# One up stage of a four-layer transformer: the high weights meet the features' high and low parts in a single matmul of 512 columns

## The chip, the cores and the metric

The kernel runs on one NeuronCore of a Trainium2 chip. The metric is device microseconds of one execution. The reader will meet five engines: TensorE (PE in the rows; its weight loads are PEld), VectorE (DVE), ScalarE (ACT), GpSimd (POOL) and SyncE (SP), which here only issues DMAs. Each engine works through its own program in order and waits on semaphores that the others raise.

## The reference

The reference is two small transformer blocks of two layers each, for 256 tokens of 1024 features. Every layer is a mixer (attention or a recurrence) and a feed-forward part. The change lies in the feed-forward part of the very last layer (`2.1` in the kernel), which works on the 256 latent tokens alone:

```python
def conv_ffn(h, w_up, conv_w, conv_b, w_down):        # D_FF = 2816
    u = h @ w_up                                      # [256, 1024] @ [1024, 5632]
    u = depthwise_conv(u, conv_w, width 3, along the tokens) + conv_b
    gate, val = jnp.split(u, 2, axis=-1)
    return (jax.nn.silu(gate) * val) @ w_down
```

All of it is float32. TensorE multiplies in the narrower format fp32r here, so each operand is split into a high part (the value rounded to fp32r) and a low part (what is left), and a product is the sum of high x high, low x high and high x low.

## The kernel before

The weights come from HBM as slots of 1 MB, three of which are in SBUF at once (`SLOTS = 3`). A slot is two halves. For each half ScalarE writes the high part (`ahead`, L336; four buffers, `HIGHS = 4`) and GpSimd then the low part over the raw weights (`lows_G`, L343). SyncE issues the next transfer into a slot when TensorE has read both of its halves (L2790).

The up stage runs over 22 rounds (`FC`), one for each 128 columns of the hidden layer. A round has two halves of weights, u = 0 (gate) and u = 1 (value), and TensorE (`up_T`) does for each of them eight products, k = 0 to 7, over the 1024 features: 48 matmuls of 256 columns in a round, three for each product (`product`, L349 to L351), all into the first 256 columns of a PSUM bank. Round f uses banks 2 (f mod 4) and 2 (f mod 4) + 1, so it waits until VectorE is done with round f - 4 (step "low").

What follows a round, in the order in which each engine's program has it:

- ScalarE (`up_A`): the high part of the first half of round f + 2 (a wait for its transfer and for the buffer), then the wait for the matmuls of round f, then the middle tap of the convolution with its bias for u = 0 and 1 (L1472, "mid", PSUM to SBUF), the high part of the second half of round f + 2, SiLU of the gate (L1476), and, when VectorE has formed the product, the high part of the hidden values (L1478).
- VectorE (`up_V_both`): for each u the two outer taps (L1510, L1513; they read the bank and add to what ScalarE wrote), then the low part of the hidden values of round f - 1 (`up_low_V`, L1483), then SiLU times value (L1521).
- GpSimd: the low parts of the two halves of round f + 2.

The down stage (`down_T`) starts behind four small matmuls for the gate rows (`gates_T`, L1674) and a wait for the low part of round 20, as it takes over banks 0 and 1 first. That low part stands in VectorE's round 21, so it follows the matmuls of round 21. The down stage has 22 halves; for each one TensorE does 12 matmuls of 512 columns with the hidden values as one operand.

Nothing plans this order: it is written out in the loops. Each wait names the step of another engine that it needs.

Of the kernel before, what the change touches and what calls it, by code (L numbers as in the profile page):

```python
# [7 lines left out]
ALU = mybir.AluOpType  # L8
ACT = mybir.ActivationFunctionType
F32 = mybir.dt.float32  # L10
F32R = mybir.dt.float32r
# [4 lines left out]
KT = D // P  # L16
# [85 lines left out]
def program(nc, io, out, known, noted, debug=None):  # L102
    with ExitStack() as ctx:
# [4 lines left out]
        def sb(name, width, dtype=F32, over=None):  # L108
            at = used[0] if over is None else over
            if over is None:  # L110
                used[0] += -(-width // 8) * 8
            return nc.alloc_sbuf_tensor_at(name, [P, width], dtype, offset=base + 4 * at)
# [7 lines left out]
        ring_high = sb("weights_high", HIGHS * HALF, F32R)  # L120
        x_t = sb("x_tokens", TT * D)
        nt_at = used[0]
        nt_high = sb("normed_features_high", KT * 512, F32R)
        nt_low = sb("normed_features_low", KT * 512, F32R)
        m_rows = sb("minus_M_rows", 1024, F32, nt_at)
        att_rows_a = sb("attention_rows", 2048, F32, nt_at + KT * 512)
        att_rows_b = sb("attention_turned", 1024, F32, nt_at + 1024)
# [5 lines left out]
        qkt = sb("qk_features", 7168)  # L133
# [46 lines left out]
        def done(*step):  # L180

            return known.get(step, 0)
# [4 lines left out]

        ident = const("ident")
        xt = x_t[:, :].rearrange("p (t d) -> p t d", t=TT)
        nTh = nt_high[:, :].rearrange("p (k t) -> p k t", k=KT)  # L190
        nTl = nt_low[:, :].rearrange("p (k t) -> p k t", k=KT)
        wslot = ring[:, :].rearrange("p (s n) -> p s n", s=SLOTS)
        wlow = ring_low[:, :].rearrange("p (s n) -> p s n", s=SLOTS)
        whigh = ring_high[:, :].rearrange("p (s n) -> p s n", s=HIGHS)
# [151 lines left out]
        def product(T, out_, left, right, first, last):  # L346

            (lh, ll), (rh, rl) = left, right
            T.eng.matmul(out_, lh, rh, start=first, stop=False)  # L349
            T.eng.matmul(out_, ll, rh, start=False, stop=False)  # L350
            return T.eng.matmul(out_, lh, rl, start=False, stop=last)  # L351
# [1065 lines left out]
        def up_bank(ph, f, u, n):  # L1417

            return psum[f % 4][:, u * n:(u + 1) * n] if ph in WITH_ADA else psum[2 * (f % 4) + u][:, 0:n]

        def up_T(T, ph, lo, n, ada, normed):
            tile = 0
            T.eng.wait_ge(vector_done, done("V", normed, "features", 0))
            for f in range(FC):
                if f >= 4:
                    T.eng.wait_ge(vector_done, done("V", ph, "low", f - 4))
                if f == 0:
                    both = [take_half(T) for u in range(2)]
                    for k in range(KT):
                        T.eng.wait_ge(vector_done, done("V", normed, "low", k))  # L1430
                        for u, (wh, wl, m) in enumerate(both):
                            i = product(T, up_bank(ph, f, u, n), (wh[:, k, :], wl[:, k, :]), (nTh[:, k, lo:lo + n], nTl[:, k, lo:lo + n]),
                                        k == 0 and (u == 0 or ph not in WITH_ADA), k == KT - 1 and (u == 1 or ph not in WITH_ADA))
                            if k == KT - 1:
                                half_read(T, i, m)
                        if normed in WIDE_FRONTS and k < 4:
                            wide_turn_T(T, normed, k + 4)
                for u in range(2 if f > 0 else 0):
                    wh, wl, m = take_half(T)
                    for k in range(KT):  # L1440
                        i = product(T, up_bank(ph, f, u, n), (wh[:, k, :], wl[:, k, :]), (nTh[:, k, lo:lo + n], nTl[:, k, lo:lo + n]), k == 0, k == KT - 1)
                    half_read(T, i, m)
                T.note(("T", ph, "up", f))
                for _ in range(ADA_AFTER[f] if ada else 0):
                    ada_tile_T(T, ph, tile, 1 if ph == WITH_ADA[1] else 0)
                    tile += 1
# [14 lines left out]
        def up_A(A, ph, n, taps, both):  # L1461
            mid, bias = taps
            m0 = first_half[ph]
            ahead(A, m0 + HIGHS)
            for f in range(FC):

                ahead(A, m0 + 2 * f + 1 + HIGHS)
                A.eng.wait_ge(tensor_done, done("T", ph, "up", f))
                if f >= 2:
                    A.eng.wait_ge(vector_done, done("V", ph, "product", f - 2))  # L1470
                for u in range(2 if both else 1):
                    A.eng.activation(cbuf(f, u, n), up_bank(ph, f, u, n), ACT.Identity,  # L1472
                                     scale=mid(u, f), bias=bias(u, f)).then_inc(scalar_done, A.one(("A", ph, "mid", f, u)))
                ahead(A, m0 + 2 * f + 2 + HIGHS)
                A.eng.wait_ge(vector_done, done("V", ph, "conv", f))
                A.eng.activation(up_bank(ph, f, 0, n) if both else cbuf(f, 2, n), cbuf(f, 0, n), ACT.Silu).then_inc(scalar_done, A.one(("A", ph, "silu", f)))  # L1476
                A.eng.wait_ge(vector_done, done("V", ph, "product", f))
                A.eng.activation(hidh(f, n), up_hidden(ph, f, n), ACT.Copy).then_inc(scalar_done, A.one(("A", ph, "high", f)))  # L1478
# [23 lines left out]

        def up_V_both(V, ph, n, tap):
            for f in range(FC):
                for u in range(2):
                    V.eng.wait_ge(scalar_done, done("A", ph, "mid", f, u))
                    g = up_bank(ph, f, u, n).rearrange("p (s t) -> p s t", t=SEQ)
                    c = cbuf(f, u, n).rearrange("p (s t) -> p s t", t=SEQ)
                    V.eng.wait_ge(vector_done, V.n)
                    V.eng.scalar_tensor_tensor(out=c[:, :, 1:], in0=g[:, :, 0:SEQ - 1], scalar=tap(u, 0, f),  # L1510
                                                      in1=c[:, :, 1:], op0=ALU.mult, op1=ALU.add).then_inc(vector_done, V.one())
                    V.eng.wait_ge(vector_done, V.n)
                    V.eng.scalar_tensor_tensor(out=c[:, :, 0:SEQ - 1], in0=g[:, :, 1:], scalar=tap(u, 2, f),  # L1513
                                                      in1=c[:, :, 0:SEQ - 1], op0=ALU.mult, op1=ALU.add).then_inc(vector_done, V.one())
                    if u == 0:
                        V.note(("V", ph, "conv", f))
                if f >= 1:
                    up_low_V(V, ph, f - 1, n)
                V.eng.wait_ge(scalar_done, done("A", ph, "silu", f))
                V.eng.wait_ge(vector_done, V.n)  # L1520
                V.eng.tensor_tensor(up_hidden(ph, f, n), cbuf(f, 1, n), up_bank(ph, f, 0, n), ALU.mult).then_inc(vector_done, V.one(("V", ph, "product", f)))  # L1521
            V.eng.wait_ge(vector_done, V.n)
            up_low_V(V, ph, FC - 1, n)
# [1332 lines left out]
```

## Time and profile before

| what | value |
|---|---|
| three timed runs | 1927.30, 1928.31, 1928.49 us; median 1928.31 |
| span of the profiled execution | 1926.7 us, first to last instruction; the page gives no other time for it |
| TensorE busy in that span | 1815.9 us, 94% |
| mean granted TensorE clock | 0.977 of full speed |
| first matmul of the last up stage, first matmul of the last down stage | 1726.30 us, 1857.17 us |

A timed run is thus 0.6 to 1.8 us longer than this span. A row of the timeline has the start in us from the span's beginning, the duration in us, engine and line, the operation, what it writes and reads, and in brackets the idle time in front of it and what ended it. "x2" joins two instructions of one kind. Consecutive matmuls overlap, so what TensorE needs for one is read from start to start, not from the duration in the row; the same holds for ScalarE and VectorE, where a row can begin slightly before the one ahead of it has ended.

### The profile page before, as it was taken

To read this page: it belongs to the slowest core of one execution; us is meant where nothing else is said; L and a number is where in the kernel's file an instruction comes from. 1 tells how busy PE (TensorE), PEld (TensorE's weight loads), DVE (VectorE), ACT (ScalarE), POOL (GpSimd) and SP (SyncE) were. 2 spreads that over 40 slices of the span, in tenths; PEclk is the share of its full clock that TensorE was granted. 3 is DMA by queue.
4 is the path that set the end of the run, shared out by engine and by line. 5 is a ranking of instruction groups with operands and counts; after the bars stand their busy time and mean duration, and the time that the engine had idled before them with its cause. 6 is when DMAs were issued, how large, how long until landed. Compare 5 with 4: busy or idle time off the path is not lost.

```text
span 1926.7 us, 26697 instructions
## 1 busy us (share of the span) xinstructions
PE 1815.9 (94%) x10640; PEld 1484.0 (77%) x10640; DVE 710.5 (37%) x1596; ACT 878.3 (46%) x1566; POOL 937.7 (49%) x408
## 2 busy tenths in 40 slices
PE   8999999999699999989899999999999898899998
PEld 6668887877588878878555688888878876679986
DVE  3433222145333234382356343434301353344421
ACT  4655444346554434433334444444322354556653
POOL 5645666775257657442102224444444251138876
PEclk9999999999899999999999899999999999999999
DMA  7337997443189964322000023433322440136654
GB/s 264 99 99 242 306 305 255 161 161 122 44 257 305 303 228 170 103 79 79 32 1 1 14 75 88 109 88 102 95 77 99 99 128 26 44 88 186 186 164 142
DMA packets 257438, 261.43 MB, mean 136 GB/s; under 512 B 11147, under 2 KB 201843, under 8 KB 251043
## 3 DMA queue, kind: packets, MB, share of 16 engines
q1 hardware_dynamic: 257027, 259.14, 42.8%
q8 instruction: 85, 1.39, 0.3%
q10 hardware_dynamic: 288, 0.59, 0.1%
q14 instruction: 38, 0.31, 0.1%
HBM read 258.66 MB, written 1.05 MB: 135 GB/s over the span
## 4 chain that ended last, share of the span: by engine, by line
PE 80%; DVE 6%; ACT 6%; DMA 4%; issue 2%; POOL 1%; ACTq 0%; DVEq 0%
PE bank L349 22%; PE bank L350 21%; PE bank L351 21%; PE bank L1613 2%; PE bank L1232 2%; ACT weights_high L336 1%; ACT work L1350 1%; PE bank L1202 1%; PE bank L1957 1%; DMA work<-in_ada_w 1%; PE bank L416 1%; DVE work L1311 1%; PE bank L564 1%; PE bank L1257 1%; PE bank L923 1%
## 5 line engine op out<-in xcount | busy, mean ns | idle before, releaser
L343 POOL TENSOR_TENSOR weights_low<-weights,weights_high 128x1024 fp32r<-128x1024 f32 (+1 forms) x388 | 918.7, 2384 | 853.8 <-ACT weights_high L336 853.4
L336 ACT ACTIVATE weights_high<-weights 128x1024 fp32r<-128x1024 f32 (+1 forms) x388 | 401.9, 1046 | 469.8 <-PE bank L351 139.9
L349 PE MATMUL bank<-normed_features_high,weights_high 128*128 128x256 f32 (+1 forms) x1408 | 441.0, 313 | 1.0 <-DVE normed_features_low L476 0.4
L350 PE MATMUL bank<-normed_features_high,weights_low 128*128 128x256 f32 (+1 forms) x1408 | 435.6, 309 | 0.0
L351 PE MATMUL bank<-normed_features_low,weights_high 128*128 128x256 f32 (+1 forms) x1408 | 435.5, 309 | 0.0
L349 PEld LDWEIGHTS bank<-normed_features_high,weights_high 128*128 128x128 f32 x1408 | 268.3, 191 | 51.3 <-issue 36.2
L349 PE MATMUL bank<-weights_high,normed_features_high 128*128 128x512 f32 (+4 forms) x752 | 290.1, 386 | 13.4 <-DVE big L727 5.4
L351 PEld LDWEIGHTS bank<-normed_features_low,weights_high 128*128 128x128 f32 x1408 | 268.4, 191 | 13.8
L350 PEld LDWEIGHTS bank<-normed_features_high,weights_low 128*128 128x128 f32 x1408 | 268.5, 191 | 13.7
L351 PE MATMUL bank<-weights_low,normed_features_high 128*128 128x512 f32 (+4 forms) x752 | 275.3, 366 | 0.0
L350 PE MATMUL bank<-weights_high,normed_features_low 128*128 128x512 f32 (+4 forms) x752 | 274.9, 366 | 0.0
L349 PEld LDWEIGHTS bank<-weights_high,normed_features_high 128*128 128x128 f32 x752 | 145.7, 194 | 47.5 <-issue 15.9
L349 PE MATMUL bank<-weights_high,hidden_high 128*128 128x512 f32 x440 | 175.4, 399 | 4.1 <-DVE hidden_low_narrow L1483 2.6
L351 PE MATMUL bank<-weights_low,hidden_high 128*128 128x512 f32 x440 | 173.0, 393 | 0.0
L351 PEld LDWEIGHTS bank<-weights_low,normed_features_high 128*128 128x128 f32 x752 | 145.1, 193 | 21.7
L350 PEld LDWEIGHTS bank<-weights_high,normed_features_low 128*128 128x128 f32 x752 | 146.0, 194 | 17.4
L1492 DVE SCALAR_TENSOR_TENSOR qk_features<-bank,convcol,qk_features 128x255 f32<-128x255 f32 x88 | 42.4, 482 | 208.2 <-ACT qk_features L1472 206.6
L349 PEld LDWEIGHTS bank<-weights_high,hidden_high 128*128 128x128 f32 x440 | 83.9, 191 | 29.1 <-DVE hidden_low_narrow L1483 3.4
L350 PE MATMUL bank<-weights_high,hidden_low_narrow 128*128 128x512 f32 x264 | 104.5, 396 | 0.0
L351 PEld LDWEIGHTS bank<-weights_low,hidden_high 128*128 128x128 f32 x440 | 83.7, 190 | 18.2
L748 DVE TENSOR_TENSOR bank<-bank,gate_rows 128x512 f32<-128x512 f32 x20 | 13.9, 696 | 209.6 <-PE bank L351 209.6
L1478 ACT ACTIVATE hidden_high<-bank 128x256 fp32r<-128x256 f32 (+1 forms) x88 | 38.6, 438 | 114.3 <-DVE bank L1521 80.9
(324 smaller groups left out, 2111.0 us busy)
## 6 DMA issues: line engine op xcount, KB each, us to landing
work<-in_ada_w SPq DMA_DIRECT2D x48, 1024.0 KB, 8.3
weights<-in_ffn_w_up SPq DMA_DIRECT2D x44, 1024.0 KB, 6.2
weights<-in_ffn_up SPq DMA_DIRECT2D x44, 1024.0 KB, 6.0
weights<-in_ffn_w_down SPq DMA_DIRECT2D x20, 1024.0 KB, 5.1
weights<-in_ffn_down SPq DMA_DIRECT2D x20, 1024.0 KB, 5.0
weights<-in_diff_w_qkv SPq DMA_DIRECT2D x12, 1024.0 KB, 5.2
weights<-in_hyb_w_in SPq DMA_DIRECT2D x11, 1024.0 KB, 5.4
weights<-in_odd_w_in SPq DMA_DIRECT2D x9, 1024.0 KB, 5.2
```

The costliest lines, as they stand in the source:

```text
L336: A.eng.activation(high(whigh[:, m % HIGHS, :]), raw(wslot[:, u % SLOTS, :]), ACT.Copy).then_inc(scalar_done, A.one(("A", "high", m)))
L343: G.eng.tensor_tensor(raw(wlow[:, u % SLOTS, :]), raw(wslot[:, u % SLOTS, :]), high(whigh[:, m % HIGHS, :]).bitcast(F32), ALU.subtract).th ...
L349: T.eng.matmul(out_, lh, rh, start=first, stop=False)
L350: T.eng.matmul(out_, ll, rh, start=False, stop=False)
L351: return T.eng.matmul(out_, lh, rl, start=False, stop=last)
L416: T.eng.matmul(psum[bank][:, 0:P], ident, ident, start=True, stop=True)
L564: i = T.eng.matmul(wide_k(k)[:, j * P:(j + 1) * P], xt[:, j, k * P:(k + 1) * P], diag(j), start=True, stop=True)
L923: i = T.eng.matmul(o, l, r, start=(first and c == 0), stop=(last and c == nc_ - 1))
L1232: i = T.eng.matmul(psum[SCORES[x]][:, a:b], l, r, start=(m == 0), stop=(m == len(terms) - 1))
L1478: A.eng.activation(hidh(f, n), up_hidden(ph, f, n), ACT.Copy).then_inc(scalar_done, A.one(("A", ph, "high", f)))
L1492: V.eng.scalar_tensor_tensor(out=c[:, back:n], in0=g[:, 0:n - back], scalar=tap(2 - back, f), in1=c[:, back:n], op0=ALU.mult, op1=ALU.add) ...
L1613: i = T.eng.matmul(psum[4 + g][32 * j:32 * j + 2 + 2 * layer, :], (silu_below if layer else silu_c)[:, k, :], w[:, j * 512:(j + 1) * 512], ...
```

## The change

In stage `2.1 ffn up` alone, the products high x high and high x low become one matmul: the stationary operand is the high weights, the moving operand is the features' high part (256 columns) and their low part (256 columns), which now lie in one tensor, and the 512 results fill a whole bank. The third matmul (low weights x high features, 256 columns) adds to the first half of the bank. So two sums stand in each bank, and something has to add them: ScalarE copies columns 256 to 511 of both banks to SBUF ("aside"), and VectorE adds each copy to the first half of its bank ("whole"). ScalarE's middle tap waits for that. The low part of round f - 1 moves ahead of round f's taps in VectorE's program. Other stages are left as they were.

```diff
-        nt_high = sb("normed_features_high", KT * 512, F32R)
-        nt_low = sb("normed_features_low", KT * 512, F32R)
+        nt_both = sb("normed_features_high_low", 2 * KT * 512, F32R)
...
+        nTb = nt_both[:, :].rearrange("p (h k t) -> p h k t", h=2, k=KT)
...
+        PAIRED = ("2.1 ffn up",)
+
+        def aside_of(f, u, n):
+            b = (f % 2) * 3 + u
+            return qkt[:, b * 512 + n:b * 512 + 2 * n]
+
+        def paired_product(T, f, u, wh, wl, k, lo, n):
+            bank = psum[2 * (f % 4) + u]
+            T.eng.matmul(bank[:, 0:2 * n].rearrange("p (h t) -> p h t", h=2), wh, nTb[:, :, k, lo:lo + n], start=(k == 0), stop=False)
+            return T.eng.matmul(bank[:, 0:n], wl, nTh[:, k, lo:lo + n], start=False, stop=(k == KT - 1))
...
                     for k in range(KT):
+                        if ph in PAIRED:
+                            i = paired_product(T, f, u, wh[:, k, :], wl[:, k, :], k, lo, n)
+                            continue
                         i = product(T, up_bank(ph, f, u, n), (wh[:, k, :], wl[:, k, :]), (nTh[:, k, lo:lo + n], nTl[:, k, lo:lo + n]), k == 0, k == KT - 1)
...
                 if f >= 2:
                     A.eng.wait_ge(vector_done, done("V", ph, "product", f - 2))
+                if ph in PAIRED:
+                    for u in range(2):
+                        A.eng.activation(aside_of(f, u, n), psum[2 * (f % 4) + u][:, n:2 * n], ACT.Copy).then_inc(scalar_done, A.one(("A", ph, "aside", f, u)))
                 for u in range(2 if both else 1):
+                    if ph in PAIRED:
+                        A.eng.wait_ge(vector_done, done("V", ph, "whole", f, u))
                     A.eng.activation(cbuf(f, u, n), up_bank(ph, f, u, n), ACT.Identity,
...
             for f in range(FC):
+                if ph in PAIRED:
+                    V.eng.wait_ge(tensor_done, done("T", ph, "up", f))
+                    for u in range(2):
+                        bank = psum[2 * (f % 4) + u]
+                        V.eng.wait_ge(scalar_done, done("A", ph, "aside", f, u))
+                        V.eng.tensor_tensor(bank[:, 0:n], bank[:, 0:n], aside_of(f, u, n), ALU.add).then_inc(vector_done, V.one(("V", ph, "whole", f, u)))
+                    if f >= 1:
+                        up_low_V(V, ph, f - 1, n)
...
-                if f >= 1:
+                if f >= 1 and ph not in PAIRED:
                     up_low_V(V, ph, f - 1, n)
```

## Rows read from the trace of the kernel before

**Rows 1.** The page, part 1: busy time of the engines over the span.

```profile
PE 1815.9 (94%) x10640; PEld 1484.0 (77%) x10640; DVE 710.5 (37%) x1596; ACT 878.3 (46%) x1566; POOL 937.7 (49%) x408
```

**Rows 2.** Windows: stretch, length, PE, PEld, DVE, ACT, POOL busy, clock, DMA share, GB/s.

```profile
1820.00:1840.00 20.00, 20.00 (x169) 20.00 (x168) 9.78 (x22) 13.35 (x23) 16.60 (x7) 1.00 0.68 189
```

**Rows 3.** Timeline of PE from the last products of the up stage into the down stage.

```profile
1853.04 0.28 PE L349 MATMUL bank<-normed_features_high,weights_high 128*128 128x256 f32 x1
1853.16 0.28 PE L350 MATMUL bank<-normed_features_high,weights_low 128*128 128x256 f32 x1
1853.28 0.28 PE L351 MATMUL bank<-normed_features_low,weights_high 128*128 128x256 f32 x1
1853.49 1.13 PE L1674 MATMUL bank<-mod,con 4*128 4x512 f32 x4
1857.17 0.79 PE L349 MATMUL bank<-weights_high,hidden_high 128*128 128x512 f32 x1 [2.56 <-DVE hidden_low_narrow L1483]
1857.77 0.63 PE L350 MATMUL bank<-weights_high,hidden_low_narrow 128*128 128x512 f32 x1
```

**Rows 4.** Timeline of PE in the down stage, matmuls of 512 columns at full clock.

```profile
1862.27 0.39 PE L350 MATMUL bank<-weights_high,hidden_low_narrow 128*128 128x512 f32 x1
...
1865.67 0.39 PE L350 MATMUL bank<-weights_high,hidden_low_narrow 128*128 128x512 f32 x1
```

**Rows 5.** Timeline of ACT, one round of the up stage and the next one's start.

```profile
1807.70 1.06 ACT L336 ACTIVATE weights_high<-weights 128x1024 fp32r<-128x1024 f32 x1 [0.58 <-DMA weights<-in_ffn_up]
1808.67 0.55 ACT L1472 ACTIVATE qk_features<-bank,convcol 128x256 f32<-128x256 f32 x1
...
1809.57 1.06 ACT L336 ACTIVATE weights_high<-weights 128x1024 fp32r<-128x1024 f32 x1
1810.51 0.38 ACT L1476 ACTIVATE bank<-qk_features 128x256 f32<-128x256 f32 x1
1812.26 0.39 ACT L1478 ACTIVATE hidden_high<-bank 128x256 fp32r<-128x256 f32 x1 [1.36 <-DVE bank L1521]
1813.50 1.06 ACT L336 ACTIVATE weights_high<-weights 128x1024 fp32r<-128x1024 f32 x1 [0.86 <-DMA weights<-in_ffn_up]
```

**Rows 6.** Timeline of DVE, the same round.

```profile
1809.25 0.48 DVE L1510 SCALAR_TENSOR_TENSOR qk_features<-bank,convcol,qk_features 128x255 f32<-128x255 f32 x1 [2.55 <-ACT qk_features L1472]
1809.77 0.48 DVE L1513 SCALAR_TENSOR_TENSOR qk_features<-bank,convcol,qk_features 128x255 f32<-128x255 f32 x1
1810.35 0.48 DVE L1510 SCALAR_TENSOR_TENSOR qk_features<-bank,convcol,qk_features 128x255 f32<-128x255 f32 x1
1810.87 0.48 DVE L1513 SCALAR_TENSOR_TENSOR qk_features<-bank,convcol,qk_features 128x255 f32<-128x255 f32 x1
1811.27 0.41 DVE L1483 TENSOR_TENSOR hidden_low_narrow<-bank,hidden_high 128x256 fp32r<-128x256 f32 x1
1811.79 0.43 DVE L1521 TENSOR_TENSOR bank<-qk_features,bank 128x256 f32<-128x256 f32 x1
```

**Rows 7.** Timeline of ACT where transfers came late, and at the end of the stage.

```profile
1751.69 1.06 ACT L336 ACTIVATE weights_high<-weights 128x1024 fp32r<-128x1024 f32 x1 [2.34 <-DMA weights<-in_ffn_up]
...
1756.53 1.05 ACT L336 ACTIVATE weights_high<-weights 128x1024 fp32r<-128x1024 f32 x1
...
1847.67 0.39 ACT L1478 ACTIVATE hidden_high<-bank 128x256 fp32r<-128x256 f32 x1 [1.36 <-DVE bank L1521]
1847.95 1.05 ACT L336 ACTIVATE weights_high<-weights 128x1024 fp32r<-128x1024 f32 x1
...
1853.14 1.06 ACT L336 ACTIVATE weights_high<-weights 128x1024 fp32r<-128x1024 f32 x1 [0.25 <-DMA weights<-in_ffn_down]
```

**Rows 8.** Timeline of POOL, the same round as rows 5 and 6.

```profile
1808.84 4.78 POOL L343 TENSOR_TENSOR weights_low<-weights,weights_high 128x1024 fp32r<-128x1024 f32 x2 [0.75 <-ACT weights_high L336]
```

**Rows 9.** Timeline of DVE at the end of the up stage: round 20's low part.

```profile
1856.70 0.41 DVE L1483 TENSOR_TENSOR hidden_low_narrow<-bank,hidden_high 128x256 fp32r<-128x256 f32 x1
```

**Rows 10.** Windows: the first microsecond of the down stage, columns as in rows 2.

```profile
1857.00:1858.00 1.00, 0.82 (x2) 0.73 (x3) 0.55 (x2) 0.31 (x1) 1.00 (x1) 0.50 0.97 375
```

More of the change, by code:

```diff
@@ L189, in program @@
         xt = x_t[:, :].rearrange("p (t d) -> p t d", t=TT)
-        nTh = nt_high[:, :].rearrange("p (k t) -> p k t", k=KT)
-        nTl = nt_low[:, :].rearrange("p (k t) -> p k t", k=KT)
+        nTh = nt_both[:, 0:KT * 512].rearrange("p (k t) -> p k t", k=KT)
+        nTl = nt_both[:, KT * 512:2 * KT * 512].rearrange("p (k t) -> p k t", k=KT)
+        nTb = nt_both[:, :].rearrange("p (h k t) -> p h k t", h=2, k=KT)
         wslot = ring[:, :].rearrange("p (s n) -> p s n", s=SLOTS)
@@ L1431, in up_T @@
                         for u, (wh, wl, m) in enumerate(both):
-                            i = product(T, up_bank(ph, f, u, n), (wh[:, k, :], wl[:, k, :]), (nTh[:, k, lo:lo + n], nTl[:, k, lo:lo + n]),
+                            i = paired_product(T, f, u, wh[:, k, :], wl[:, k, :], k, lo, n) if ph in PAIRED else product(T, up_bank(ph, f, u, n), (wh[:, k, :], wl[:, k, :]), (nTh[:, k, lo:lo + n], nTl[:, k, lo:lo + n]),
                                         k == 0 and (u == 0 or ph not in WITH_ADA), k == KT - 1 and (u == 1 or ph not in WITH_ADA))
```

## The prediction

> **What bounds the kernel now.** I read the page's busy times first: TensorE has 94% of the span [rows 1], so the question is whether it is the bound inside the stage that changes. The windows say yes: 20.00 of 20 us busy at full clock, with VectorE at 9.8, ScalarE at 13.4 and GpSimd at 16.6 [rows 2]. The timeline of TensorE gives the pace. A matmul of 256 columns starts every 0.120 us [rows 3], so a round of 48 takes 5.76 us, and the last one ends at 1853.28 + 0.12 = 1853.40. Counting back, round f ends at D(f) = 1853.40 - 5.76 (21 - f).
>
> Then I read what else goes round in that time. ScalarE's round runs from one first-half cast (L336) to the next: 1807.70 to 1813.50, with idle time waiting for the transfer and for VectorE's product [rows 5]. D(12) = 1801.56, so this cast starts 6.14 us after round 12 ended and freed the slot, and the next one, 6.18 after D(13). Two late transfers show what ScalarE's round is worth when nothing holds it: the cast at 1751.69 starts 7.73 us after D(2), and the next follows 4.84 later without a wait for its transfer; 1848 shows the same, with 0.28 from the last operation to the next cast [rows 7]. So ScalarE needs 4.84 of 5.76 us, and that spare 0.9 us is what catches up after a late transfer.
>
> **TensorE's part.** A matmul of 512 columns starts every (1865.67 - 1862.27) / 15 = 0.2267 us [rows 4]. Two of 256 take 0.240. So both sizes carry 0.0133 us beyond their columns at full clock (256 / 2400 = 0.1067, 512 / 2400 = 0.2133), and the change removes that once for each product: 16 x (0.2267 + 0.120) = 5.547 us a round. Rounds 1 to 21 save 21 x 0.213 = 4.48 us; round 0 is paced by the norm's features and counts nothing. Whether two strided halves stream like 512 adjacent columns is in no row. Bounds: 0.2267 below; above, 0.240 (no gain) or one more 0.0133 (0.253, a loss of 4.5 us). I take 0.2267, the nearest row, as only the address pattern differs.
>
> The Trainium skill speaks against this gain: "TensorE: Matmul & The Clock Gate", section "Back-to-back issue gap", gives 262 and 518 cycles for 256 and 512 columns, so a pair would save only 6 cycles, some 2.5 ns, and the stage an estimated 0.8 us. The rows show 13.3 ns, five times that, in both sizes, so the measurement decides.
>
> **ScalarE's and VectorE's part.** Per round ScalarE gets two copies of 128x256 out of PSUM. The nearest row is L1478, 0.39 us, the next operation 0.28 after its start [rows 5, 7]. VectorE gets two additions of the kind of L1521, 0.43 us [rows 6]. Both engines have room by busy time (2 x 0.39 on 13.4/20, 2 x 0.43 on 9.8/20), so the sum is not of busy time but of the chain, because the engines now hand over twice more per round. From the first-half cast at 0:
>
> - aside 0 at 0.97 (as the middle tap now, 1808.67 - 1807.70), aside 1 at 1.25; aside 0 ends 1.35. VectorE starts 0.03 after ScalarE ends (1809.22 to 1809.25) and ScalarE 0.04 after VectorE (1812.22 to 1812.26).
> - whole 0 from 1.38 to 1.81; whole 1 at 1.73, low of round f - 1 at 2.08, ending 2.49, as an instruction that needs no wait starts 0.08 before its forerunner ends (1810.87 + 0.48 against 1811.27).
> - middle tap 0 at 1.85, tap 1 at 2.30, second cast at 2.75 (0.45 each), free at 3.69.
> - VectorE's first outer tap waits for all its own work: 2.49 + 0.11 (as L1521 behind L1483) = 2.60; the others at +0.52, +0.58, +0.52, the last at 4.22. SiLU (3.69) is hidden under them.
> - product at 4.22 + 0.58 = 4.80, high part at +0.47 = 5.27, next cast at +0.28 = 5.55.
>
> All durations from [rows 5 to 7]. ScalarE's round grows from 4.84 to 5.55 us, while TensorE's shrinks from 5.76 to 5.547: no spare is left. Below: if the moved low part costs nothing, the first outer tap follows middle tap 0 at 2.43 and the round is 5.38. Above: if each of five added waits costs the 0.06 by which a second wait lengthens a step now (0.58 against 0.52), 5.85. GpSimd's two low parts take 4.78 [rows 8] and stay inside. The DMAs are unchanged, a little denser.
>
> **Cover that goes.** GpSimd's low part follows the cast by 1.14 and takes 2.39 [rows 5, 8], and TensorE needs it one round end later: a cast may start up to 5.547 - 3.58 = 1.97 us behind D(f) before TensorE waits. Normally it would be 6.15 - 5.55 = 0.6 behind. The late transfer puts round 3's cast at 1751.69 - 2 x 0.213 = 1751.26, which is 2.18 behind D(3) = 1749.08, so TensorE waits some 0.2 to 0.3. Before, the next two rounds caught up; now nothing does, and the lag stays until the stage ends.
>
> **The hand-over to the down stage.** The first down matmul waits for round 20's low part [rows 3, 9]. Before, it stood behind all four taps, and the down stage began 1857.17 - 1853.14 = 4.03 after ScalarE's last cast. Now it stands ahead of them: 2.49 + 0.06 = 2.55 after that cast, a gain of 1.5 us against the lag that ScalarE carries.
>
> **The sum.** Last cast: 1751.26 + 18 x 5.55 = 1851.16. First down matmul: 1853.71 instead of 1857.17, so 3.46 us earlier. (Seen from TensorE: 4.48 saved, 0.28 lost waiting for weights, 0.74 more in the hand-over.) Half clock at the start of the down stage [rows 10] makes a matmul of 512 columns last 512 / 1200 = 0.43 us instead of 0.2267, for the first 3 us some seven of them, 1.4 us in all; the pause before it stays about as long as now, so I count no change, with 1.4 either way. The down stage shifts as it is: its transfers hang on its own reads. Behind the last high part ScalarE still ends its round later than now relative to the hand-over, so the fifth down half's weights lose most of their cover; I count that at nothing. Span 1926.7 - 3.5 = 1923.2; the median of the runs lies 1.6 above the span, so 1928.31 - 3.46 = 1924.8 us.
>
> **Rivals.**
>
> 1. *TensorE alone sets the pace.* The late transfer does not recur, or ScalarE's round is 5.45 and catches up. Up stage ends 1853.40 - 4.48 = 1848.92, last cast 0.65 later, down stage at 1852.1: 5.0 us gained, 1923.3. For it: only two of the transfers were clearly late; against: the margin is 0.1 us a round. Chance 0.31.
> 2. *ScalarE's round becomes the bound and the time rises.* Place: the wait of the middle tap for "whole". At 5.74 the gain is used up (18 x 0.19 = 3.4); at 5.85 the down stage starts 1751.26 + 18 x 5.85 + 2.7 = 1859.3, 2.1 later: 1930.4. For it: five added waits on two engines; against: the row-by-row sum. Chance 0.20.
> 3. *The wide matmul saves nothing:* two strided halves cost what two matmuls do, 0.240, so the 0.0133 stays with each half. TensorE's round stays 5.76, ScalarE keeps up, and only the hand-over remains: last cast 1853.14, 2.55 behind it 1855.7, 1.5 gained, 1926.8. At 0.253 instead it is 3.0 slower, 1931.3. For it: no row has a moving operand in two pieces; against: rows 4 show 512 columns with one 0.0133. Chance 0.12. The page named above makes the same mechanism a small one, 2.5 ns, and would put this rival at an estimated 1926.0.
>
> The forecast has 0.37.
>
> **How the numbers follow.** A change within 0.2%, 3.9 us, can't be told from none here. The forecast (-3.5) and rival 1 (-5.0) lie on both sides of it: with the clock's 1.4 either way I give about 0.35 of the forecast's chance and 0.75 of rival 1's to faster (0.13 + 0.23, and 0.01 from the others): 0.37. Slower by over 3.9 us needs the upper ends of rivals 2 and 3 with the clock against it: 0.08. The rest, 0.55, is the same. The range reaches from rival 1 with part of the clock's gain (1922.3) to rival 2 (1930.4).
>
> **What would show it.** Right: in the changed stage, matmuls 0.227 and 0.120 apart in turn; ScalarE's casts about 5.55 apart, without a wait for the transfer behind a late one; the middle tap behind "whole"; round 20's low part about 2.5 us behind the last cast. Wrong: TensorE idle in most rounds behind GpSimd with casts over 5.7 apart (rival 2), casts waiting for their transfer in nearly every round (rival 1), or pairs 0.36 or more apart (rival 3).

## The result and the profile after

The changed kernel took 1925.89 us (median of 22 runs) beside 1931.53 us of the kernel before (22 runs). The ratio is 0.9977, with a 95% interval of 0.9969 to 0.9985: faster by 2.9 to 6.0 us, 4.4 by the ratio itself (the medians lie 5.6 us apart, the means 4.6). The interval straddles the 0.2% at which the prediction parted "faster" from "the same". The profiled execution has a span of 1922.7 us, 4.0 less than before. It was timed at 1924.51, 1.8 above its own span; the 0.6 to 1.8 given for the kernel before sets one span against three executions.

From the traces, in us (a round's end is its last matmul's start + 0.12; rounds 1 to 21 of the up stage are counted, as in the prediction):

| stretch | before | after | difference |
|---|---|---|---|
| first matmul of the up stage | 1726.30 | 1726.55 | +0.25 |
| rounds 1 to 21 | 120.96 | 118.73 | -2.23 |
| last product to first down matmul | 3.77 | 2.96 | -0.81 |
| down stage, first to last matmul | 61.85 | 60.71 | -1.15 |

Together that is -3.94; the rest of the 4.0 is round 0 and rounding. TensorE still has 94% of the span, as in [rows 1]; page, part 1:

```profile
PE 1811.8 (94%) x10288; PEld 1463.3 (76%) x10288; DVE 724.7 (38%) x1640; ACT 891.6 (46%) x1610; POOL 938.3 (49%) x408
```

Windows of the changed kernel, columns as in [rows 2], in the stage and at the start of the down stage:

```profile
1820.00:1840.00 20.00, 20.00 (x115) 17.32 (x115) 12.98 (x31) 14.78 (x28) 17.04 (x8) 1.00 0.74 204
1854.00:1855.00 1.00, 0.64 (x3) 0.56 (x4) 0.86 (x3) 1.00 (x3) 1.00 (x1) 1.00 1.05 410
```

TensorE is never idle in these 20 us of the stage and stays at full clock; no wait of it stands in the trace until the hand-over. VectorE went from 9.8 to 13.0 of 20 us, ScalarE from 13.4 to 14.8. The second row answers [rows 10]: here the granted clock stays at 1.00 where it was 0.50 before.

Timeline of TensorE, the changed kernel, where [rows 3] had a matmul every 0.120 us, and its hand-over to the down stage:

```profile
1800.16 0.40 PE L1431 MATMUL bank<-normed_features_high_low,weights_high 128*128 128x512 f32 x1
1800.40 0.28 PE L1432 MATMUL bank<-normed_features_high_low,weights_low 128*128 128x256 f32 x1
1800.51 0.40 PE L1431 MATMUL bank<-normed_features_high_low,weights_high 128*128 128x512 f32 x1
...
1801.22 0.40 PE L1431 MATMUL bank<-normed_features_high_low,weights_high 128*128 128x512 f32 x1
...
1851.28 0.28 PE L1432 MATMUL bank<-normed_features_high_low,weights_low 128*128 128x256 f32 x1
1851.48 1.13 PE L1703 MATMUL bank<-mod,con 4*128 4x512 f32 x4
1854.36 0.50 PE L349 MATMUL bank<-weights_high,hidden_high 128*128 128x512 f32 x1 [1.75 <-DVE hidden_low_narrow L1504]
```

Three pairs take 1801.22 - 1800.16 = 1.06, so 0.353 us a pair, and the whole stretch agrees: 118.73 / (21 x 16) = 0.3534. The sum of the two sizes, each in a stream of its own, was 0.2267 + 0.120 = 0.347. In place of 0.2267 and 0.120 the starts lie 0.23 to 0.24 and 0.11 to 0.12 apart.

ScalarE, one round of the changed kernel from first-half cast to first-half cast, as [rows 5] for before, and the last first-half cast of the stage:

```profile
1761.64 1.05 ACT L336 ACTIVATE weights_high<-weights 128x1024 fp32r<-128x1024 f32 x1
1762.59 0.65 ACT L1489 ACTIVATE qk_features<-bank 128x256 f32<-128x256 f32 x2
1763.54 1.02 ACT L1493 ACTIVATE qk_features<-bank,convcol 128x256 f32<-128x256 f32 x2 [0.30 <-DVE bank L1531]
1764.45 1.06 ACT L336 ACTIVATE weights_high<-weights 128x1024 fp32r<-128x1024 f32 x1
1765.40 0.38 ACT L1497 ACTIVATE bank<-qk_features 128x256 f32<-128x256 f32 x1
1766.94 0.39 ACT L1499 ACTIVATE hidden_high<-bank 128x256 fp32r<-128x256 f32 x1 [1.15 <-DVE bank L1550]
1767.22 1.05 ACT L336 ACTIVATE weights_high<-weights 128x1024 fp32r<-128x1024 f32 x1
...
1851.79 1.05 ACT L336 ACTIVATE weights_high<-weights 128x1024 fp32r<-128x1024 f32 x1
```

VectorE, the same round:

```profile
1763.07 0.76 DVE L1531 TENSOR_TENSOR bank<-bank,qk_features 128x256 f32<-128x256 f32 x2 [1.74 <-ACT qk_features L1489]
1763.74 0.42 DVE L1504 TENSOR_TENSOR hidden_low_narrow<-bank,hidden_high 128x256 fp32r<-128x256 f32 x1
1764.26 0.48 DVE L1539 SCALAR_TENSOR_TENSOR qk_features<-bank,convcol,qk_features 128x255 f32<-128x255 f32 x1
...
1766.47 0.43 DVE L1550 TENSOR_TENSOR bank<-qk_features,bank 128x256 f32<-128x256 f32 x1
```

ScalarE's round, from one first-half cast to the next, is 1767.22 - 1761.64 = 5.58 with no wait for a transfer in it. TensorE's is 5.65, so TensorE remains the bound, by 0.07 us.

Two questions stood after this. Why does a pair cost 353 ns and not 347? And what of the 4 us belongs to the matmuls, what to the moved low part, what to the clock?

### The profile page after: what moved, and what is told of

Same layout as the page of the kernel before. It is cut to its first block, busy times and chain, and to the rows that moved or that the text cites. A ratio compares the mean times of both kernels' runs of the same rounds, so it can differ in the third digit from the quotient of the medians.

```text
span 1922.7 us, 26103 instructions
## 1 busy us (share of the span) xinstructions
PE 1811.8 (94%) x10288; PEld 1463.3 (76%) x10288; DVE 724.7 (38%) x1640; ACT 891.6 (46%) x1610; POOL 938.3 (49%) x408
## 4 chain that ended last, share of the span: by engine, by line
PE 79%; DVE 7%; ACT 7%; DMA 4%; issue 2%; POOL 1%; ACTq 0%; DVEq 0%
PE bank L349 20%; PE bank L350 19%; PE bank L351 19%; PE bank L1431 4%; PE bank L1642 2%; PE bank L1432 2%; PE bank L1232 2%; ACT weights_high L336 2%; ACT work L1350 1%; PE bank L1202 1%; PE bank L1986 1%; DMA work<-in_ada_w 1%; DVE work L1311 1%; PE bank L564 1%; PE bank L1257 1%
## 5 line engine op out<-in xcount | busy, mean ns | idle before, releaser
L336 ACT ACTIVATE weights_high<-weights 128x1024 fp32r<-128x1024 f32 (+1 forms) x388 | 401.9, 1046 | 449.9 <-PE bank L351 142.6
L349 PE MATMUL bank<-normed_features_high_low,weights_high 128*128 128x256 f32 (+1 forms) x1056 | 340.9, 323 | 0.6 <-DVE normed_features_high_low L476 0.5
L350 PE MATMUL bank<-normed_features_high_low,weights_low 128*128 128x256 f32 (+1 forms) x1056 | 336.0, 318 | 0.0
L351 PE MATMUL bank<-normed_features_high_low,weights_high 128*128 128x256 f32 (+1 forms) x1056 | 335.9, 318 | 0.0
L349 PE MATMUL bank<-weights_high,normed_features_high_low 128*128 128x512 f32 (+4 forms) x752 | 289.3, 385 | 13.2 <-DVE big L727 5.4
L351 PE MATMUL bank<-weights_low,normed_features_high_low 128*128 128x512 f32 (+4 forms) x752 | 274.9, 366 | 0.0
L350 PE MATMUL bank<-weights_high,normed_features_high_low 128*128 128x512 f32 (+4 forms) x752 | 274.6, 365 | 0.0
L349 PEld LDWEIGHTS bank<-normed_features_high_low,weights_high 128*128 128x128 f32 x1056 | 200.8, 190 | 50.7 <-issue 35.4
L351 PEld LDWEIGHTS bank<-normed_features_high_low,weights_high 128*128 128x128 f32 x1056 | 200.9, 190 | 13.8
L350 PEld LDWEIGHTS bank<-normed_features_high_low,weights_low 128*128 128x128 f32 x1056 | 200.9, 190 | 13.7
L349 PEld LDWEIGHTS bank<-weights_high,normed_features_high_low 128*128 128x128 f32 x752 | 145.4, 193 | 47.3 <-issue 15.9
L351 PEld LDWEIGHTS bank<-weights_low,normed_features_high_low 128*128 128x128 f32 x752 | 144.9, 193 | 21.6
L350 PEld LDWEIGHTS bank<-weights_high,normed_features_high_low 128*128 128x128 f32 x752 | 145.6, 194 | 17.3
L1431 PE MATMUL bank<-normed_features_high_low,weights_high 128*128 128x512 f32 x352 | 124.9, 400 | 0.4 <-DVE normed_features_high_low L478 0.4
L1432 PE MATMUL bank<-normed_features_high_low,weights_low 128*128 128x256 f32 x352 | 98.8, 281 | 0.0
```

The lines of the kernel that those rows point to most:

```text
L336: A.eng.activation(high(whigh[:, m % HIGHS, :]), raw(wslot[:, u % SLOTS, :]), ACT.Copy).then_inc(scalar_done, A.one(("A", "high", m)))
L1431: T.eng.matmul(bank[:, 0:2 * n].rearrange("p (h t) -> p h t", h=2), wh, nTb[:, :, k, lo:lo + n], start=(k == 0), stop=False)
L1432: return T.eng.matmul(bank[:, 0:n], wl, nTh[:, k, lo:lo + n], start=False, stop=(k == KT - 1))
```

## The experiments

All traces are read over the same stretches (us; "sum" is from the end of round 0 to the last down matmul):

| kernel | rounds 1 to 21 | ns a pair | hand-over | down | sum |
|---|---|---|---|---|---|
| before | 120.96 | 360 | 3.77 | 61.85 | 186.59 |
| after | 118.73 | 353 | 2.96 | 60.71 | 182.39 |
| after, once more | 118.72 | 353 | 2.85 | 63.39 | 184.96 |
| e1, high and low adjacent | 118.73 | 353 | 2.86 | 62.30 | 183.88 |
| e2, groups of eight | 117.32 | 349 | 3.31 | 62.13 | 182.76 |
| e10, groups of two | 117.04 | 348 | 3.39 | 60.61 | 181.04 |
| e9, a wait in each pair | 118.73 | 353 | 2.94 | 62.26 | 183.92 |
| e3, three small matmuls | 121.75 | 362 | 3.12 | 62.22 | 187.08 |
| e7, one more pair of copies | 126.87 | 378 | 5.54 | 62.09 | 194.50 |
| e5, before, low part first | 120.96 | 360 | 1.15 | 60.60 | 182.71 |
| e4, after, low part first | 118.72 | 353 | 1.15 | 61.32 | 181.19 |
| e8, e2 and e4 together | 117.34 | 349 | 1.15 | 61.69 | 180.18 |
| e11, e10 and e4 together | 117.05 | 348 | 1.15 | 61.65 | 179.86 |

The first column repeats to 0.02 us where the stage is the same, so differences of some tenths in it count. The timed runs of one kernel lie several us apart (after: 1922.36 to 1933.49), so single times tell nothing here.

### Are the two pieces of the moving operand to blame?

```diff
-nTb = ... "p (h k t) -> p h k t"     # all high parts, then all low parts
+beside = lambda k: nt_both[:, k * 512:k * 512 + 512]   # high and low of one k adjacent
...
-T.eng.matmul(bank[:, 0:2 * n].rearrange(...), wh, nTb[:, :, k, lo:lo + n], ...)
+T.eng.matmul(bank[:, 0:2 * n], wh, beside(k), ...)
```

> The features' high and low part of one k lie side by side, so the wide matmul reads 512 adjacent columns; all else is as in the changed kernel. There a pair takes 0.353 us (0.2367 + 0.1167), not 0.347. Theory A (two pieces in the moving operand cost the missing 16 cycles): pairs of 0.347, TensorE's round 5.55 us, at the pace of ScalarE's 5.58, the up stage from the end of round 0 to the end of round 21 117 us instead of 118.7. Theory B (wide and narrow in turn cost it): 0.353, 5.65 and 118.7 as they are.

Timeline of TensorE in e1:

```profile
1800.16 0.28 PE L1435 MATMUL bank<-normed_features_high_low,weights_low 128*128 128x256 f32 x1
1800.28 0.40 PE L1434 MATMUL bank<-normed_features_high_low,weights_high 128*128 128x512 f32 x1
1800.52 0.28 PE L1435 MATMUL bank<-normed_features_high_low,weights_low 128*128 128x256 f32 x1
...
1801.22 0.28 PE L1435 MATMUL bank<-normed_features_high_low,weights_low 128*128 128x256 f32 x1
```

Again 1.06 for three pairs, with 512 adjacent columns. The address pattern costs nothing, and that theory falls. (Its round 0 ended 8.6 us later than in the changed kernel's first profile, from delays further up, so its total says nothing.)

### Is it the two sizes taking turns?

```diff
-for k in range(KT): wide(k); narrow(k)
+for k in range(KT): wide(k)
+for k in range(KT): narrow(k)
```

> In each half of a round after round 0 the eight wide matmuls come first and the eight narrow ones behind them; the moving operand still has two pieces. Theory A (two pieces): wide 0.233 apart, narrow 0.120, the round stays 5.65 us. Theory B (taking turns): wide 0.227, narrow 0.120, round 5.55.

Timeline of TensorE in e2:

```profile
1801.76 2.00 PE L1456 MATMUL bank<-normed_features_high_low,weights_high 128*128 128x512 f32 x8
1803.60 1.11 PE L1458 MATMUL bank<-normed_features_high_low,weights_low 128*128 128x256 f32 x8
1804.55 0.40 PE L1456 MATMUL bank<-normed_features_high_low,weights_high 128*128 128x512 f32 x1
```

Eight wide ones take 1.84 (0.230 each), eight narrow ones 0.95 (0.119): 2.79 for half a round, where the turns took 8 x 0.3534 = 2.83 and the two sizes alone would take 8 x 0.347 = 2.77. The order of the same 32 matmuls is worth 1.41 us of the stage; going from 0.353 to 0.347 would be worth 2.2. So theory B holds for some two thirds of it.

### What about a turn costs?

Two theories were set against each other by groups of two, a third by a wait that holds nothing up.

```diff
-for k in range(KT): wide(k); narrow(k)
+for k0 in range(0, KT, 2):
+    wide(k0); wide(k0 + 1); narrow(k0); narrow(k0 + 1)
```

> The changed kernel with its matmuls in groups of two: two wide ones (k, k + 1), then the two narrow ones, so half as many turns. Measured so far for the up stage: 118.73 us one by one, 117.32 in groups of eight (347 ns a pair would give 116.5). Theory 'fixed price for a turn': 6.7 ns for each wide-narrow-wide turn; half as many leave 3.3 ns a pair, 336 x 3.3 = 1.1 us less, 117.6 us. Theory 'settling': after a turn some five wide matmuls run 2 to 9 ns long, 26 in all, as in groups of eight (234, 235, 229, 232, 231, then 227), less 7 given back by the first narrow one; in twos only the first two count, 6 + 9 - 7 = 8 ns for two pairs, 4 a pair, 117.85 us. If grouping by two does nothing, 118.7.

Timeline of TensorE in e10:

```profile
1800.15 0.63 PE L1457 MATMUL bank<-normed_features_high_low,weights_high 128*128 128x512 f32 x2
1800.62 0.39 PE L1459 MATMUL bank<-normed_features_high_low,weights_low 128*128 128x256 f32 x2
...
1801.54 0.63 PE L1457 MATMUL bank<-normed_features_high_low,weights_high 128*128 128x512 f32 x2
```

Four pairs take 1801.54 - 1800.15 = 1.39, so 0.348 each, and the stretch is 117.04. Both theories miss: half as many turns remove three quarters of the cost (1.69 of 2.2 us), and groups of two are a little better than groups of eight. So it isn't a fixed price for each turn, nor one that adds up as in groups of eight.

```diff
 for k in range(KT):
+    T.eng.wait_ge(vector_done, done("V", normed, "features", 0))   # done long ago
     i = paired_product(...)
```

> The changed kernel with one more wait of TensorE in front of each of its pairs, on a step that is long done (the features' first part), so it never stops anything by itself. In the run with the extra pair of copies, TensorE's last eight pairs ahead of a wait it really stood at took 347 ns each, the others 350 to 353. Theory 'run-ahead': taking turns costs something only while TensorE's instructions run far ahead of its matmuls; a wait between the pairs holds that back, so pairs come to about 347 ns and the up stage (end of round 0 to the last product) falls from 118.73 to 117.2 us, where ScalarE's round of 5.58 is the bound. Rival 'turns': the cost hangs on the sizes in turn alone; pairs stay at 353.3 ns and the stage at 118.7. Second rival: the wait itself costs issue time, pairs over 356 ns and the stage over 119.7.

Rounds 1 to 21 took 118.73 again, 353 ns a pair. A wait between the pairs that is already met neither helps nor costs; as it need not hold TensorE's instructions back, 'run-ahead' is not refuted by it. Why single turns cost 6.7 ns a pair and double ones 1.6 stays open. What is shown: as long as nothing stops TensorE, single turns cost 353 ns in every half of every round (the changed kernel in both profiles, e1, e9 and e4), and the order decides the price. Where TensorE is made to stop, that no longer holds: e7 below has single turns at both paces, and not only ahead of a wait, as this experiment took it to be.

### What the change is worth without the wide matmul

The same stage with both halves of the bank, the copies and the additions, but three matmuls of 256 columns for each product:

```diff
-T.eng.matmul(bank[:, 0:2 * n]..., wh, nTb[:, :, k, lo:lo + n], start=(k == 0), stop=False)
+T.eng.matmul(bank[:, 0:n], wh, nTh[:, k, lo:lo + n], start=(k == 0), stop=False)
+T.eng.matmul(bank[:, n:2 * n], wh, nTl[:, k, lo:lo + n], start=False, stop=False)
```

> High x low goes to the second half of the bank by a matmul of 256 columns of its own; the copies aside, the additions and the moved low part stay. So TensorE's saving is gone and the rest is left. Expected: 0.120 a matmul, round 5.76, up stage 121.0 us; ScalarE's round of 5.58 has 0.18 to spare and does not set the pace; the down stage's first matmul 2.3 to 3.0 us behind the last one of the up stage (3.8 before, 3.0 in the changed kernel). Rival (the additions on ScalarE and VectorE cost TensorE time): up stage over 121.5 or TensorE idle behind GpSimd.

The stretch took 121.75, that is 21 x 5.76 = 120.96 and 0.79 more. That meets the mark set for the rival, but the place is a late transfer and not the added operations: transfers were clearly late twice early in this execution, and the second one reached TensorE. ScalarE's cast (L336) behind it, e3:

```profile
1765.14 1.06 ACT L336 ACTIVATE weights_high<-weights 128x1024 fp32r<-128x1024 f32 x1 [1.35 <-DMA weights<-in_ffn_up]
```

GpSimd's low part behind the late cast, e3:

```profile
1766.28 2.40 POOL L343 TENSOR_TENSOR weights_low<-weights,weights_high 128x1024 fp32r<-128x1024 f32 x1 [1.82 <-ACT weights_high L336]
```

TensorE, e3:

```profile
1767.98 0.28 PE L1433 MATMUL bank<-normed_features_high_low,weights_low 128*128 128x256 f32 x1
1768.82 0.36 PE L1431 MATMUL bank<-normed_features_high_low,weights_high 128*128 128x256 f32 x1 [0.56 <-DVE qk_features L1543]
```

The row of TensorE names VectorE, but the work it needs is the low part of the weights, which ends at 1766.28 + 2.40 = 1768.68, 0.14 ahead of the matmul (0.05 in the waits of e7; the other 0.09 stays open). The gap is 0.84 - 0.12 = 0.72 us. In the nine rounds that follow ScalarE's casts stand 5.57 to 5.58 apart: it catches up 0.18 a round at TensorE's 5.76, where before the change it had 0.9.

The stretch and the hand-over (3.12, expected 2.3 to 3.0) make 124.87 us here, against 124.73 before and 121.69 in the changed kernel. With the late transfer's 0.79 taken off it is 124.08: what the change gains in the stage comes from the wide matmul, and the rest of it is worth some 0.65 us, all in the hand-over.

### How near ScalarE's round is to being the bound

One more pair of copies of the same kind in each round, into a part of SBUF that is free:

```diff
+for u in range(2):
+    A.eng.activation(qkt[:, 3072 + u * n:3072 + (u + 1) * n], psum[2 * (f % 4) + u][:, n:2 * n], ACT.Copy)
 for u in range(2):
     A.eng.activation(aside_of(f, u, n), psum[2 * (f % 4) + u][:, n:2 * n], ACT.Copy)
```

> The changed kernel with the two copies aside done twice (the first pair into a spare place that nobody reads). Theory (ScalarE's round is a chain, and beyond TensorE's pace it is the bound): two copies more at 0.28 to 0.33 each put ScalarE's round at 6.1 to 6.2 us; TensorE's own round of 5.65 first runs ahead for some four rounds and then waits for GpSimd's low part every round; the up stage takes 127 to 129 us instead of 118.7. Rival (ScalarE has spare time and the copies are hidden): up stage within 1 us of 118.7.

ScalarE's first-half casts, e7, one round apart:

```profile
1785.16 1.05 ACT L336 ACTIVATE weights_high<-weights 128x1024 fp32r<-128x1024 f32 x1
...
1791.29 1.05 ACT L336 ACTIVATE weights_high<-weights 128x1024 fp32r<-128x1024 f32 x1
```

Waits of TensorE, e7 (us in total, times, longest):

```profile
PE bank L1431 <- POOL weights_low L343: 3.8, 17, 0.3
```

Wide matmuls of TensorE, e7, around two of these waits:

```profile
1789.62 0.39 PE L1431 MATMUL bank<-normed_features_high_low,weights_high 128*128 128x512 f32 x1
...
1791.36 0.39 PE L1431 MATMUL bank<-normed_features_high_low,weights_high 128*128 128x512 f32 x1
...
1792.11 0.50 PE L1431 MATMUL bank<-normed_features_high_low,weights_high 128*128 128x512 f32 x1 [0.24 <-POOL weights_low L343]
...
1795.74 0.40 PE L1431 MATMUL bank<-normed_features_high_low,weights_high 128*128 128x512 f32 x1
...
1797.51 0.40 PE L1431 MATMUL bank<-normed_features_high_low,weights_high 128*128 128x512 f32 x1
...
1798.23 0.49 PE L1431 MATMUL bank<-normed_features_high_low,weights_high 128*128 128x512 f32 x1 [0.21 <-POOL weights_low L343]
...
1798.68 0.40 PE L1431 MATMUL bank<-normed_features_high_low,weights_high 128*128 128x512 f32 x1
...
1800.76 0.40 PE L1431 MATMUL bank<-normed_features_high_low,weights_high 128*128 128x512 f32 x1
```

ScalarE's round is 6.13, TensorE waits behind GpSimd in 17 rounds, and the stage follows ScalarE's pace: 126.87 (127 to 129 expected), 8.1 us longer. Rival 2's mechanism is real. The changed kernel escaped it by the 0.07 us between 5.58 and 5.65.

The rows show something else. The five pairs from 1789.62 to 1791.36, ahead of the first wait, take 0.348 us each, the five from 1795.74 to 1797.51, ahead of the second, 0.354, and the six from 1798.68 to 1800.76, behind it, 0.347. In the first four rounds, before the first of the 17 waits, pairs take 353 ns. Of the 34 halves of the later rounds, 15 run at about 347, 8 of them ahead of a wait and 7 behind one, and the others at 353. So it isn't the wait ahead that makes turns free, as e9 assumed: the same order runs at one of two paces, and the faster one appears only in this kernel and only from round 5 on, when GpSimd has begun to hold TensorE up. What picks the pace stays open.

### The low part alone

```diff
 for f in range(FC):
+    if f >= 1: up_low_V(V, ph, f - 1, n)      # ahead of everything of round f
     ...
-    if f >= 1: up_low_V(V, ph, f - 1, n)
```

In the kernel before, and nothing else of the change:

> The kernel before with one edit: in this stage VectorE forms round f - 1's low part at the head of round f instead of behind the taps. Matmuls unchanged. Theory (the hand-over hangs on the place of round 20's low part): it is ready before round 21 ends, the first down matmul follows the gate matmuls, 1.2 to 1.4 us behind the up stage's last one instead of 3.8; with a pause that short the half clock at the start of the down stage goes too (1.4 us); in all 3.5 to 4 us less, ratio about 0.998. Rival: something else of the hand-over is late (the weights of the first down halves, ScalarE's gate rows), and under 1.5 us is gained.

In the changed kernel, ahead of the additions too:

> The changed kernel with one edit: VectorE forms round f - 1's low part at the head of round f, ahead of the two additions instead of behind them. Theory: two things move. ScalarE's round falls from 5.58 to about 5.4 us, since the first outer tap then waits for the middle tap (2.43 after the cast) and no longer for the low part, so casts wait for transfers again while TensorE's round stays 5.65; and the first down matmul follows the gate matmuls, 1.2 us behind the up stage's last one instead of 3.0, without half clock behind it. Rival: ScalarE's round stays 5.58, or the pause stays over 2 us because the weights of the down stage are late.

TensorE, e5, at the hand-over:

```profile
1852.75 0.28 PE L351 MATMUL bank<-normed_features_low,weights_high 128*128 128x256 f32 x1
1852.96 1.13 PE L1676 MATMUL bank<-mod,con 4*128 4x512 f32 x4
1854.02 0.50 PE L349 MATMUL bank<-weights_high,hidden_high 128*128 128x512 f32 x1
```

Waits of TensorE behind it, e4 (between 1850 and 1866; columns as above):

```profile
PE bank L349 <- POOL weights_low L343: 0.3, 1, 0.3
```

In e5 the first down matmul follows the gate rows without a pause: 2.62 us less in the hand-over and 1.25 less in the down stage, which no longer starts at half clock. These 3.9 us are nearly the 4.2 that the whole change shows in the same sum; to the first down matmul alone, without the clock's part, they are 2.6 against 3.0. Timed: 1924.61 us (12 runs) beside 1929.79 (17), ratio 0.9981 (0.9964 to 0.9998). In e4 the hand-over is the same 1.15, and ScalarE's round falls from 5.58 to 5.45. TensorE then waits a little for the fifth down half's weights, whose cover is gone: 0.27 us in e4, 0.42 in e8.

### Parts put together

> Both edits that the other runs point to: the eight wide matmuls of a half ahead of the eight narrow ones (5.58 us a round instead of 5.65), and round f - 1's low part at the head of VectorE's round. Expected: up stage 117.2 us, down stage 1.2 us behind it, no half clock; from the end of round 0 to the first down matmul 118.4 us, against 124.7 before and 121.7 in the changed kernel; in all some 7 us under the kernel before, ratio 0.996. Rival: ScalarE's round stays the bound at 5.58 and a late transfer is kept to the end, 1 to 2 us less gain; or the fifth half of the down stage's weights is late, a wait of 0.5 to 1 us in the down stage.

> Two parts together: the matmuls in groups of two (two wide, then two narrow; 348.3 ns a pair alone) and round f - 1's low part at the head of VectorE's program for round f (hand-over 1.15 us alone, ScalarE's round 5.45). If the two add: up stage 117.0 us, hand-over 1.15, together 118.2 from the end of round 0 to the first down matmul (before 124.73, the changed kernel 121.69, groups of eight with the low part first 118.49), no pause and no half clock at the start of the down stage, a wait of 0.4 to 0.7 us behind GpSimd at the fifth down half; about 1921.5 us, 0.9962 of the kernel before. Rival: the good pace of groups of two came of ScalarE's round of 5.57 standing just behind it; with ScalarE at 5.45 it falls back to the 349 ns of groups of eight, up stage 117.3.

TensorE, e11, at the hand-over:

```profile
1848.98 1.13 PE L1707 MATMUL bank<-mod,con 4*128 4x512 f32 x4
1850.03 0.50 PE L349 MATMUL bank<-weights_high,hidden_high 128*128 128x512 f32 x1
```

The parts add. e8 needs 118.49 from the end of round 0 to the first down matmul (before: 124.73), e11 118.20, with ScalarE's free round at 5.45: the pace of groups of two doesn't come from ScalarE behind them. Timed, e8 has 1922.16 us (12 runs) beside 1929.38 (17), ratio 0.9966 (0.9948 to 0.9985); e11 has 1922.08 (6 runs) beside 1930.28 (11), ratio 0.9954 (0.9938 to 0.9971). Both beat the kernel before. Against the first profile of the changed kernel the traces show 2.2 us (e8) and 2.5 us (e11) less in the sum, but the intervals overlap with the changed kernel's, so the timed runs don't show that they beat it.

### The clock at the start of the down stage

> The changed kernel once more, for a second profile. Theory: pairs of 0.353 us, ScalarE's round 5.57 to 5.58 where no transfer holds it, up stage 118.7 us plus what late transfers add, down stage 2.5 to 2.6 us behind ScalarE's last cast. Half clock at the start of the down stage hangs on more than the pause's length (pauses of 1.65 and 1.90 us had it, one of 1.75 had not), so it may stand here; then the down stage takes 62.1 to 62.3 us instead of 60.7.

TensorE, the changed kernel once more, at the hand-over:

```profile
1851.58 0.79 PE L349 MATMUL bank<-weights_high,hidden_high 128*128 128x512 f32 x1 [1.64 <-DVE hidden_low_narrow L1504]
1852.17 0.63 PE L350 MATMUL bank<-weights_high,hidden_low_narrow 128*128 128x512 f32 x1
```

Its windows (columns as in [rows 2]):

```profile
1851.00:1852.00 1.00, 0.42 (x1) 0.42 (x2) 0.90 (x3) 1.00 (x3) 1.00 (x1) 0.50 1.02 395
...
1853.00:1857.00 4.00, 4.00 (x11) 3.11 (x10) 1.55 (x4) 2.12 (x5) 2.33 (x1) 0.50 0.07 26
```

The same kernel, the same 118.72 and a shorter pause (1.64 against 1.75), but this time the clock goes to 0.50 (1.2 GHz) for 6.8 us, and the down stage takes 63.39 instead of 60.71, more than the 62.1 to 62.3 expected. So the 1.15 us that the first profile had gained in the down stage can't be put down to the change. Of the 4.2 us in its sum there remain 2.2 in the matmuls and 0.8 in the hand-over, 3.0 in all; the second profile has 3.2 over the same stretch.

## Why the prediction came out as it did

It said 1924.8 us; the runs gave 1925.89. That these two are only 1.1 apart is in part luck: the forecast took 3.46 off three runs of the kernel before with a median of 1928.31, and over 22 runs that kernel takes 1931.53. The gain was larger than forecast, 4.4 us by the ratio. Its sum, and what the first profile shows of it:

| term of the sum | predicted | measured |
|---|---|---|
| TensorE, rounds 1 to 21 | -4.48 | -2.23 |
| waits for weights in the stage | +0.28 | 0 |
| hand-over, seen from TensorE | +0.74 | -0.81 |
| first down matmul, counted from the end of round 0 | -3.46 | -3.04 |
| down stage | 0, 1.4 either way | -1.15 |

The total came near because terms missed in opposite directions.

- **TensorE's part** was mis-sized by half, and it is the step that failed. The two durations were right for a stream of one size [rows 3, 4], but no row had the two sizes in turn. The prediction asked whether two strided halves stream like adjacent columns; e1 shows that they do. The doubt it did not raise is the order: grouping the same matmuls gives back 1.41 (e2) and 1.69 (e10) of the 2.2 us that were missing. So half of what rival 3 feared happened, by another mechanism than rival 3's. By the gaps of isolated matmuls in the Trainium skill ("TensorE: Matmul & The Clock Gate", section "Back-to-back issue gap") the saving would have been an estimated 0.8 us; the measured 2.23 lies between that and the prediction.
- **ScalarE's round** was predicted at 5.55 and measured at 5.58. Step by step from the cast at 1761.64: first copy at 0.95 (0.97 predicted), first addition 1.43 (1.38), middle tap 1.90 (1.85), low part 2.10 (2.08), second cast 2.81 (2.75), first outer tap 2.62 (2.60), product 4.83 (4.80), high part 5.30 (5.27). Single steps slipped by up to 0.07 (first copy to first addition 0.48 instead of 0.41), but along the chain the slips add up to 0.03, a tenth of the 0.30 of the upper bound.
- **The late transfer** did not recur in the profiled execution: no wait of TensorE in the stage, so the 0.28 is missing. (Its 3.58 us from cast to need holds 0.05 more than the two terms it names, 1.14 + 2.39; the waits of e7 show such 0.05 between GpSimd's end and the matmul.) That nearly all of the spare is gone was right in kind, 0.07 us a round being left: e3 shows a late cast reaching TensorE with 0.72, and e7 what happens when ScalarE's round is longer than TensorE's.
- **The hand-over**: first down matmul 1854.36 - 1851.79 = 2.57 behind the last cast (2.55 predicted, 4.03 before). Seen from TensorE it became shorter and not longer, because the last cast stood only 0.39 behind the end of the up stage and not 1.96: TensorE's slower pace and the missing late transfer left ScalarE no lag to carry. The two misses above are thus paid back here.
- **The clock** was counted as no change, with 1.4 either way. The down stage of the first profile is 1.15 shorter than before, that of the second 1.53 longer, just beyond the allowance (6.8 us at half clock, against 3.4 before). Pauses of 1.64, 1.65, 1.73, 1.90, 2.10, 2.56 and 4.32 us were followed by half clock, pauses of 1.75 and 2.17 were not, and without a pause (e4, e5, e8, e11) it never came. Keeping the allowance in the range and out of the sum was right.
- **The fifth down half** was warned of and counted at nothing: a wait for its weights shows only once the hand-over is down to 1.15 (0.27 to 0.55 in e4, e8 and e11).
- **Of the rivals**, rival 1 (TensorE alone sets the pace) describes the mechanism of the profile, at half its price for the matmuls: no wait of TensorE in the stage and ScalarE's rounds a little shorter than TensorE's. The forecast's own mechanism, a lag of ScalarE that lasts to the end of the stage, did not show. Rival 2 was 0.07 us a round away.

## What to carry to other kernels

A duration read from a stream of equal instructions holds for that stream; where a change mixes sizes, keep a bound for the order, and try groups of two before more: here the same matmuls cost 353 ns a pair one by one and 348 two by two. Compare the rounds of all engines, not their busy shares: 0.07 us a round is all that kept ScalarE from being the bound here, and half a us more in its round (e7) made the stage 8.1 us longer. And look at the hand-over behind a loop first: moving one small instruction of VectorE gave, by itself, nearly as much as the whole change (2.6 against 3.0 us up to the first down matmul).

## What was not expected of the hardware

- Matmuls of 512 and 256 columns with new weights each: 226.7 and 120 ns in a stream of one size, 353.4 a pair in turn, 348.3 in twos, 349.2 in eights. Where TensorE is stopped again and again (e7), single turns run at 347 in 15 of 42 half rounds and at 353 in the others. Adjacent or separate halves of the moving operand make no difference in turn, nor does a wait that is already met. The mechanism was not found.
- Whether the granted clock falls after a short pause differs between executions of the same kernel (1.75 us without, 1.64 us with), and so does the stretch at half clock: 3.4 us in most, 6.8 us in one. It was worth up to 2.7 us of a difference of 4.
